# PEER experts of a two-layer trunk on one Trainium2 core: expert rows gathered as 32 slots of four tokens, and summed on TensorE in four column groups

## The edit

Slots are regrouped. A gather still brings 128 rows of 8 KB, but now 32 slots of four tokens: with the token's number written as 32 a + 4 r + g, gather (r, q, a) puts slot 32 q + s of token 32 a + 4 r + g on partition 32 g + s. There are 10 row buffers instead of 8, and a batch is four gathers (a = 0 to 3).

- `PERM` (PE, then `permuted` on DVE): expert numbers and gates, computed a token to a partition as before, are brought into the new order by 32 matmuls of 32 columns into PSUM, and 48 (tile 0) or 40 (tiles 1 and 2) small DVE operations out of it. The gathers of a tile start behind it (`routed`).
- `SPREAD`: for each (r, a) the four tokens' vectors are copied onto 32 partitions each, by 8 matmuls with N = 512 (two halves c of the row, four column groups g) and two ACT copies into one of five buffers `spread_h`. Tile 0, which is gathered in two halves, has 64 of them, tiles 1 and 2 have 32 each.
- `DOTS`: DVE multiplies a row buffer's `u` half with the spread vectors and sums, one instruction for each gather, four in a row.
- `SUM`: ACT takes the gelu of the batch's four columns at once, DVE multiplies with the gates into a narrow matrix Z, and PE adds up the weighted rows: 8 matmuls with N = 512 (two halves c, four column groups a), accumulating over the tile's 32 batches in PSUM banks 6 and 7. Their end (`v_done`) frees the batch's four row buffers.
- Routing of the next tile is cut into 18 pieces, one behind each batch from the third on; the gates and `PERM` of the next tile follow at batches 21 and 23.
- `OUT`: DVE scales both PSUM halves by the residual gate and adds them to the tokens.
- Tile 0's queries are now computed whole, ahead of its scores; ACT takes all 16 query results of tiles 1 and 2, ahead of tile 0's exponential. The routing of tile 0 is done whole before its first gather.
- The hardware loop over layers, and those over trips, are gone: the program is written out.

```diff
+ACC = (6, 7)
+BATCH = 4
+NB = SLOTS // BATCH
+NH = 5
+ROWS = 10
...
+def gather_order(t):
+
+    halves = [(0, 1), (2, 3)] if t == 0 else [(0, 1, 2, 3)]
+    return [(r, q, a) for qs in halves for r in range(8) for q in qs for a in range(4)]
...
+ROUTE_FIRST, ROUTE_PIECES = 2, 19
+
+
+def expert_order():
+
+    yield "ROUTE", 0, None
+    yield "PERM", 0, None
+    for t in range(T):
+        quads, first, last = spreads(t)
+        for u in range(len(quads)):
+            if first[u] < BATCH:
+                yield "SPREAD", t, u
+        for b in range(NB):
+            yield "DOTS", t, b
+            for u in range(len(quads)):
+                if first[u] // BATCH == b + 1:
+                    yield "SPREAD", t, u
+            yield "SUM", t, b
+            if t < T - 1:
+                if b < 2:
+                    yield "SCORES", t + 1, 2 * b
+                    yield "SCORES", t + 1, 2 * b + 1
+                elif b - ROUTE_FIRST < ROUTE_PIECES:
+                    yield "PIECE", t + 1, b - ROUTE_FIRST
+                elif b == ROUTE_FIRST + ROUTE_PIECES:
+                    yield "GATES", t + 1, None
+                elif b == ROUTE_FIRST + ROUTE_PIECES + 2:
+                    yield "PERM", t + 1, None
+        yield "OUT", t, None
...
-                            pool.wait_ge(S["slot_done"], i * (2 * U) + (t * SLOTS + r * U + k + 1))
-                            pass_wait(r * U + k)
-                            nc.gpsimd.indirect_dma_start(row(k), None, io["experts"],
-                                                         bass.IndirectOffsetOnAxis(ap=stage[:, r, k:k + 1], axis=0))\
-                                .then_inc(K.gathered[k], 16)
...
+                    if own >= ROWS:
+                        pool.wait_ge(S["v_done"], (own - ROWS) // BATCH + 1)
+                    nc.gpsimd.indirect_dma_start(row(k), None, io["experts"],
+                                                 bass.IndirectOffsetOnAxis(ap=ei[:, t % 2, n:n + 1], axis=0))\
+                        .then_inc(K.gathered[k], 16)
...
-                        nc.scalar.activation(gel[:, r, k:k + 1], dots[:, r, k:k + 1], ACT.Gelu).then_inc(S["gelu_done"], 1)
...
+            for m in range(16):
...
+                if step == "SPREAD":
...
+                    if n_use >= NH:
+                        act.wait_ge(S["dot_done"], use_last(n_use - NH) + 1)
+                    for c in range(2):
+                        name = ("spread", t, u, c)
+                        K.wait_full(act, name)
+                        K.took(nc.scalar.copy(spread_h[:, n_use % NH, c * 512:(c + 1) * 512], K.bank(name)[:, :]), name)
...
+                    nc.scalar.activation(gel[:, j % 2, :], dots[:, j % 2, :], ACT.Gelu).then_inc(S["gelu_done"], 1)
...
+                if step == "PERM":
+                    name = ("perm", t)
+                    pe.wait_ge(S["perm_in"], t + 1)
+                    K.wait_bank(pe, name)
+                    for v, src in enumerate((e1, ex.rearrange("p a b -> p (a b)"))):
+                        for g in range(4):
+                            sel = K.ident.rearrange("p (n g) -> p g n", g=4)[:, g, :]
+                            for q in range(4):
+                                mm = nc.tensor.matmul(K.bank(name)[32 * g:32 * g + 32, v * P + 32 * q:v * P + 32 * q + 32],
+                                                      src[:, 32 * q:32 * q + 32], sel, start=True, stop=True)
...
+                    tok = 32 * a + 4 * r
+                    for c in range(2):
+                        name = ("spread", t, i, c)
+                        K.wait_bank(pe, name)
+                        for g in range(4):
+                            mm = nc.tensor.matmul(K.bank(name)[32 * g:32 * g + 32, :], K.ident[:, tok + g:tok + g + 1].to_broadcast([P, 32]),
+                                                  K.h2(t)[:, c * 512:(c + 1) * 512], start=True, stop=True)
...
+                    pe.wait_ge(S["z_ready"], j + 1)
+                    for c in range(2):
+                        for a in range(BATCH):
+                            n = BATCH * i + a
+                            r = gather_order(t)[n][0]
+                            rw = row((base + t * SLOTS + n) % ROWS)
+                            mm = nc.tensor.matmul(K.ps[ACC[c]][32 * a:32 * a + 32, :], Z[:, j % 2, a, 28 - 4 * r:60 - 4 * r],
+                                                  rw[:, D + c * 512:D + (c + 1) * 512], start=i == 0, stop=i == NB - 1)
+                    mm.then_inc(S["v_done"], 1)
...
-                nc.vector.tensor_tensor_reduce(out=junk, in0=row(k)[:, 0:D], in1=K.h2(t), scale=1.0, scalar=0.0,
-                                               op0=ALU.mult, op1=ALU.add, accum_out=dots[:, r, k:k + 1]).then_inc(S["dot_done"], 1)
...
-                nc.vector.scalar_tensor_tensor(out=acc, in0=row(k)[:, D:2 * D], scalar=wgt[:, r, k:k + 1], in1=acc,
-                                               op0=ALU.mult, op1=ALU.add).then_inc(S["slot_done"], 1)
...
+            def permuted(t):
...
+                for qs in ([(0, 2), (2, 4)] if t == 0 else [(0, 4)]):
+                    w = (qs[1] - qs[0]) * 32
+                    for v in range(2):
+                        src = b[:, v * P + qs[0] * 32:v * P + qs[1] * 32].rearrange("p (q a r) -> p r q a", a=4, r=8)
+                        if v == 0:
+                            dst = ei[:, t % 2, n:n + w].rearrange("p (r q a) -> p r q a", r=8, a=4)
+                            for r in range(8):
+                                steps(nc.vector.tensor_copy(dst[:, r], src[:, r]))
+                        else:
+                            dst = gpm[:, t % 2, n:n + w, :].rearrange("p (r q a) m -> p r q a m", r=8, a=4)
+                            for r in range(8):
+                                for q in range(qs[1] - qs[0]):
+                                    ins = nc.vector.tensor_tensor(dst[:, r, q], src[:, r, q].unsqueeze(2).to_broadcast([P, 4, 4]),
+                                                                  masks.unsqueeze(1).to_broadcast([P, 4, 4]), ALU.mult)
...
+                if step == "DOTS":
...
+                        landed(dve, t, n)
+                        K.wait_taken(dve, ("spread", t, u, 1))
+                        if j >= 2 and a == 0:
+                            dve.wait_ge(S["gelu_done"], j - 1)
...
+                        nc.vector.tensor_tensor_reduce(out=U_rows, in0=U_rows, in1=spread_h[:, n_use % NH, :], scale=1.0, scalar=0.0,
+                                                       op0=ALU.mult, op1=ALU.add, accum_out=dots[:, j % 2, a:a + 1]).then_inc(S["dot_done"], 1)
+                if step == "SUM":
+                    j = t * NB + i
...
+                    dve.wait_ge(S["gelu_done"], j + 1)
...
+                    nc.vector.tensor_tensor(Z[:, j % 2, :, 28:32], gel[:, j % 2, :].unsqueeze(2).to_broadcast([P, BATCH, 4]),
+                                            gpm[:, t % 2, BATCH * i:BATCH * i + BATCH, :], ALU.mult).then_inc(S["z_ready"], 1)
...
-    with nc.Fori(0, DEPTH) as l:
+    for l in range(DEPTH):```

Lines of the new program: 1807 queries of tile 0, 1795 scores, 1819 queries of tiles 1 and 2, 1835 `PERM`, 1845 `SPREAD`, 1862 the sum over weighted rows, 2012 the dot, 2021 Z, 1742 the gather.

PE at the beginning of the experts, before. 1723 is tile 0's queries (four chunks of 32 matmuls), 1709 its scores:

```order
L1723 MATMUL bank<-hT,arena 128x128 [waits dve_took,weights_landed2,act_took]
L1723 MATMUL bank<-hT,arena 128x128 x31
L1723 MATMUL bank<-hT,arena 128x128 [waits dve_took,weights_landed0]
L1723 MATMUL bank<-hT,arena 128x128 x31
L1709 MATMUL bank<-arena 128x128 [waits dve_took,act_took,key_loads]
L1709 MATMUL bank<-arena 128x128 x3
L1709 MATMUL bank<-arena 128x128 [waits dve_took]
L1709 MATMUL bank<-arena 128x128 x3
L1723 MATMUL bank<-hT,arena 128x128 [waits dve_took,weights_landed1]
```

More of the change, by code:

```diff
@@ L255, in plan @@
         G.add(("n2", 0, c), "act")
[L256 to L261 removed]
+    for c in range(4):
+        G.add(("pq0", c), "act")
+        use(("big", W_PQ + c), ("pq0", c))
+    for c in range(4):
+        G.add(("ps", 0, c), "act")
     for t in (1, 2):
@@ new lines, in spread_of @@
+def spread_of(t):
+    quads, first, last = spreads(t)
+    out = []
+    for n, (r, q, a) in enumerate(gather_order(t)):
+        out.append(max(u for u in range(len(quads)) if quads[u] == (r, a) and first[u] <= n))
+    return out
+ROUTE_FIRST, ROUTE_PIECES = 2, 19
[3 more added lines that the diff above has]
+    for t in range(T):
+        quads, first, last = spreads(t)
+        for u in range(len(quads)):
[18 more added lines that the diff above has]
+        yield "OUT", t, None
@@ L323, in __init__ @@
         self.one = self.C[:, C_EPS + 1:C_EPS + 2]
-        gather = [f"rows_landed{s}" for s in range(8)]
+        gather = [f"rows_landed{s}" for s in range(ROWS)]
         self.gathered = [nc.alloc_semaphore(n) for n in gather]
@@ L1872, in slots @@
```

(17 more changed lines are left out.)

417 lines of the change are left out of this document (231 added, 186 removed).

## The computation

```python
def peer(h, w_q, keys, u, v):
    ...
        q = (hb @ w_q).reshape(PEER_BLOCK, PEER_HEADS, 2, PEER_DQ // 2)
        s = jnp.einsum('thid,ikd->thik', q, keys).astype(jnp.float32)
        s1, i1 = lax.top_k(s[:, :, 0], PEER_TOPK)
        s2, i2 = lax.top_k(s[:, :, 1], PEER_TOPK)
        cand = (s1[..., :, None] + s2[..., None, :]).reshape(PEER_BLOCK, PEER_HEADS, PEER_TOPK * PEER_TOPK)
        sc, ci = lax.top_k(cand, PEER_TOPK)
        e = (jnp.take_along_axis(i1, ci // PEER_TOPK, axis=-1) * N_KEYS
             + jnp.take_along_axis(i2, ci % PEER_TOPK, axis=-1))
        g = jax.nn.softmax(sc, axis=-1)
        act = jax.nn.gelu(jnp.einsum('thkd,td->thk', u[e], hb).astype(jnp.float32), approximate=False) * g
        return jnp.einsum('thk,thkd->td', act.astype(hb.dtype), v[e])
```

## The kernel as it stood

| | |
|---|---|
| median of 3 runs | 3953.36 us (3953.31 to 3953.59) |
| profiled execution, span | 3956.1 us |
| experts of layer 0, from tile 0's routing to the last addition | 832.3 to 1973.9 us |
| DVE busy, whole program | 3006.5 us (76%) |
| POOL busy | 1801.3 us (46%) |
| PE busy | 1703.3 us (43%) |
| ACT busy | 885.6 us (22%) |
| gathers | 768, 805 MB, 50.4% of 16 DMA engines over the span |

### Profiler output for the unedited kernel

The page is one execution under the profiler, slowest core; times in us unless marked ns, Lnnn a source line. Parts: engine busy times, 40 slices in busy tenths (PEclk is TensorE's granted clock), DMA queues, the critical chain, the costliest instruction groups (busy, mean ns, idle before and its releaser), DMA issues. The chain is left out here.

```text
span 3956.1 us, 31699 instructions
## 1 busy us (share of the span) xinstructions
PE 1703.3 (43%) x8186; PEld 1110.0 (28%) x8186; DVE 3006.5 (76%) x5489; ACT 885.6 (22%) x2552; POOL 1801.3 (46%) x1722
## 2 busy tenths in 40 slices
PE   6999899992000000000089999999910000000000
PEld 3556755572000000000045577555810000000000
DVE  1316995169999999999913249951799999999998
ACT  1114312012222222222211143120122222222222
POOL 0000400007767686799700004000178676867996
PEclk9999999996555555555589988999965555555555
DMA  5231332238888898999842313222398898989998
GB/s 209 93 122 47 126 117 85 107 140 340 361 339 358 337 387 341 365 414 413 358 195 85 143 54 122 92 85 107 145 356 365 342 362 337 389 341 364 411 415 343
DMA packets 130705, 1000.21 MB, mean 253 GB/s; under 512 B 14961, under 2 KB 16305, under 8 KB 21501
## 3 DMA queue, kind: packets, MB, share of 16 engines
q0 software_dynamic: 110592, 805.36, 50.4%
q1 hardware_dynamic: 19968, 193.12, 12.9%
HBM read 994.51 MB, written 3.90 MB: 252 GB/s over the span
## 5 line engine op out<-in xcount | busy, mean ns | idle before, releaser
L1662 POOL DMA_INDIRECT arena<-in_experts_dram,arena x768 | 1310.7, 1707 | 116.5 <-issue 13.4
L1858 DVE SCALAR_TENSOR_TENSOR arena<-arena 128x1024 f32<-128x1024 f32 x768 | 983.3, 1280 | 7.5 <-ACT arena L1697 3.4
L1851 DVE CUSTOM_DVE_ANT_0 arena<-arena,hn 128x1024 f32<-128x1024 f32 x512 | 624.7, 1220 | 30.3 <-DMA arena<-in_experts_dram,arena 16.2
L521 PE MATMUL bank<-arena,st 128*2 128x128 f32 x1536 | 56.8, 311 | 1095.4 <-DMA arena<-in_w_big_dram 1091.2
L1641 POOL TENSOR_TENSOR arena<-arena 128x1 f32<-128x1 f32 x768 | 354.3, 461 | 378.4 <-DVE arena L1858 312.0
L1695 ACT ACTIVATE arena<-arena 128x1 f32<-128x1 f32 x768 | 155.6, 203 | 1565.4 <-DVE arena L1851 1565.1
L521 PEld LDWEIGHTS bank<-arena,st 128*2 128x2 f32 x1536 | 42.0, 95 | 1108.0 <-issue 1089.5
L660 DVE SCALAR_TENSOR_TENSOR arena<-arena,vec 128x399 f32<-128x399 f32 (+1 forms) x576 | 322.5, 637 | 0.0
L1851 DVE CUSTOM_DVE_ANT_0 arena<-arena 128x1024 f32<-128x1024 f32 x256 | 311.6, 1217 | 5.3 <-DVE arena L1827 2.1
L710 PE MATMUL bank<-hT,arena 128*128 128x384 f32 x896 | 289.3, 486 | 0.0
L1643 POOL MEMSET arena<- 128x1 f32 x2 | 0.2, 98 | 628.0 <-POOLq L1374 628.0
(11 more groups left out here) (248 smaller groups left out, 2996.5 us busy)
## 6 DMA issues: line engine op xcount, KB each, us to landing
arena<-in_w_big_dram SPq DMA_DIRECT2D x80, 2048.0 KB, 7.9
arena<-in_experts_dram,arena POOLq DMA_INDIRECT x768, 8.7
arena<-mod_scratch SPq DMA_DIRECT2D x8, 1024.0 KB, 11.0
arena<-in_w_uq_dram SPq DMA_DIRECT2D x6, 768.0 KB, 4.4
arena<-in_w_ukv_dram SPq DMA_DIRECT2D x2, 1024.0 KB, 4.7
arena<-in_h0T_dram SPq DMA_DIRECT2D x2, 1024.0 KB, 5.0
out_new_state_dram<-arena SPq DMA_DIRECT2D x8, 256.0 KB, 2.7
x<-in_x_dram SPq DMA_DIRECT2D x1, 1536.0 KB
```

The costliest lines, as they stand in the source:

```text
L521: mm = K.nc.tensor.matmul(K.bank(("mod", n))[32 * j:32 * j + 2, 0:P], K.cT[:, k, :], w[:, k, j * P:(j + 1) * P], start=k == 0, stop=k == K ...
L1662: nc.gpsimd.indirect_dma_start(row(k), None, io["experts"], bass.IndirectOffsetOnAxis(ap=stage[:, r, k:k + 1], axis=0))\
L1851: nc.vector.tensor_tensor_reduce(out=junk, in0=row(k)[:, 0:D], in1=K.h2(t), scale=1.0, scalar=0.0, op0=ALU.mult, op1=ALU.add, accum_out=do ...
L1858: nc.vector.scalar_tensor_tensor(out=acc, in0=row(k)[:, D:2 * D], scalar=wgt[:, r, k:k + 1], in1=acc, op0=ALU.mult, op1=ALU.add).then_inc( ...
```

## A guess before measuring

DVE was taken as the bound, with transfers close behind; layer 0 summed to 928 + 979 + 10 + 7 = 1924 us, 50 less, 100 for both layers, so 3853 us; range 3775 to 4060 (the forecast's own 3773 to 3957).

## Timing with the edit

The kernel now needs 3.3% less time.

The changed kernel takes 3824.4 us (median of four runs, 3817.4 to 3826.2) against 3953.5 for the kernel before: ratio 0.9668, 95% interval 0.9657 to 0.9679. That is 129 us less, where 100 were forecast. The profiled execution has a span of 3824.4 us; in layer 0 the experts now go from the queries at 815.76 to the last addition at 1910.85, 1095 us, where before they took 1161 (812.72 to 1973.9).

A forecast was written before the change was run, and what follows sets the result against it.

The forecast's parts named there:

- The bound: In the experts before, DVE bounds at 2.35 us a slot; transfers stand close behind at 2.49 to 2.61 us a gather.
- The sum: Layer 0's experts end at 928 + 979 + 10 + 7 = 1924 us, against 1973.9 before: 50 us less.
- The start: Before layer 0's first gather: scores behind all queries, routing, gates and PERM; first issue at 925 us, data from 928.
- The gather: In each layer's experts, 384 gathers bound by DMA take 2.55 us each, 979 us.
- The gaps: At the two tile changes of layer 0, PERM and a tile's end stop DVE: 5 us each, 10 us.
- DVE has slack: In a batch of four gathers, DVE needs 5.5 to 8.8 us against 10.2 us of DMA.
- SPREAD and SUM: On PE, each takes 1.73 us at full clock (388 us a layer), 3.13 at half (701), hidden under DMA.
- Half clock, the first rival: PE's bursts stay at clock 0.50 and SPREADs stand ahead of SUMs: 128 us a layer lost, 4110 us; chance 0.14.
- The chain of 15.2 us: In tiles 1 and 2 at half clock, landing to new data behind four SPREADs takes 15.2 us, using up the ring's 15.3.
- The ring, the second rival: At full clock, ten rows just fail to cover batch boundaries, 1 to 2 us each: 3910 to 4010 us; chance 0.14.
- No overlap: PE's column groups do not run side by side: 1548 us of PE a layer, not 388; 4945 us; chance 0.06.
- Layers written out: Writing out the loop over layers costs or gains 0 us.

The follow-up runs named there:

- half_add: The kernel before with each slot's weighted addition made on columns 0 to 511 only: 3791.5 us, ratio 0.9587.
- no_overlap: The kernel after with all four matmuls of each SPREAD and SUM written to PSUM partitions 0 to 31 instead of four groups of 32: 5397 us (one run).

## Review

### Why the prediction was right, and where not

- **The bound: right.** DVE first, the transfers right behind; `half_add` shows it on the kernel before, and the kernel after runs at DMA 0.99 to 1.00.
- **The sum, from the queries of layer 0 on:** forecast 115 us to the first data, 979 + 10 for the gathers, 7 for the tail: 1111. Measured 104.6, 981.7 and 8.8: 1095. The 16 us twice are the 32 between 3856 and 3824. The start, the gather and the gaps were off, and the tail by 2 us:
  - *The start, 11 us too long.* The 48 small operations ahead of the first gather take 4.1 us, not 10; PERM 2.3, not 4; data move 1.8 us after an issue, not 3; the gates are done some 2 us earlier. I had priced chains of tiny operations at the whole duration of a single one, but eight of them in a row take 0.68 us, 85 ns each.
  - *The gather, 2.49 and not 2.55 us:* 23 us too much. I had taken the mean of the windows of the earlier trace rows; the one with 402, at a share of 1.00, does not come back in the full stretches of the kernel after, and why it was slow is not shown. The page of the Trainium skill that was weighed (DMA: Bandwidth & Descriptors, Anatomy of one DMA) has 436 GB/s; 421 lies between it and the value that I took.
  - *The gaps and what else lies above the best rate, 27 and not 10 us,* and mostly not where I put them. At a tile's end, near 1245 and 1565, nothing is lost (422 GB/s from 1240 to 1260 and from 1560 to 1580). Behind PERM, which I had counted in, some is (318 GB/s from 1190 to 1200). The most lies beside and behind the long routing pieces (256 GB/s from 1150 to 1160). The step that failed is "DVE has slack": 58.8 us over 18 pieces is 3.3 us on average, but four pieces take 8.5, and 8.5 + 5.5 is more than the 10.2 us of a batch.
  The last two cancel but for some 7 us. Of the 16 us 11 are the start's, some 7 these, less 2 for the tail; that the gather and the gaps cancel so far is luck.
- **SPREAD and SUM:** 1.73 us forecast at full clock, 1.91 and 1.92 measured; 3.13 at half, 3.1 to 3.6 measured. `no_overlap` confirms the division by four (3.6).
- **Half clock, the first rival:** its condition came true in part, its price did not. In tile 2, PE:

```profile
1706.62 1.92 PE L1862 MATMUL bank<-arena 128*32 128x512 f32 x16 [1.03 <-DVE arena L2021]
1714.15 3.22 PE L1862 MATMUL bank<-arena 128*32 128x512 f32 x16 [5.61 <-DVE arena L2021]
1724.10 3.36 PE L1862 MATMUL bank<-arena 128*32 128x512 f32 x16 [6.73 <-DVE arena L2021]
1734.04 3.51 PE L1862 MATMUL bank<-arena 128*32 128x512 f32 x16 [6.58 <-DVE arena L2021]
1737.38 7.04 PE L1845 MATMUL bank<-hn,consts 128*32 128x512 f32 x64
```

  and three windows inside these (clock is the third number from the end):

```profile
1706.70:1708.40 1.70, 1.70 (x16) 0.34 (x16) 1.70 (x3) 0.00 (x0) 0.00 (x0) 1.00 1.02 424
...
1734.10:1737.40 3.30, 3.30 (x20) 0.75 (x24) 1.36 (x3) 0.00 (x0) 0.00 (x0) 0.52 1.01 420
1737.50:1744.30 6.80, 6.80 (x68) 1.67 (x56) 3.47 (x6) 3.85 (x7) 4.90 (x4) 1.00 1.01 416
```

  After 5.6 to 6.7 us without work a SUM takes 3.2 to 3.5 us, at a granted clock of 0.52 in the last of them, near half; after 1.03 us it takes 1.92 at 1.00. So far the rule of the Trainium skill (TensorE: Matmul & The Clock Gate, Why this matters for your kernels) agrees. But the four SPREADs follow a SUM with no pause, are granted 1.00 and take 7.04, not 12.5, and the SUM behind such SPREADs is at 1.00 too (1706.62). The chain of 15.2 us never formed, and tile 2 (1570 to 1860) runs at 421 GB/s with a mean clock of 0.70.
- **The ring, the second rival:** its mechanism is real, its size was overdrawn. Eight rows show how near it was: with them the ratio is 0.9930, and the whole gain but some 28 us is gone.
- **No overlap:** excluded; and dearer than priced (5397, not 4945), since the waiting for Z (170 us a layer) comes on top, and a SUM takes 7.51 us, not 6.91.
- **Layers written out:** 6 us, not 0.
- **What would show it:** the DMA share and the dots' waiting held. DVE is busy 62% in the window above, not about 70. "16 records of 1862 in about 1.8 us" held only for the SUMs at full clock; the average is 3.02. "400 GB/s in every slice" failed in three slices in which gathers run throughout (383, 385, 383), the first gather came at 918.6, not 925, and the experts end at 1910.85, not 1924. Two of the signs of being wrong appeared, the half clock in the tiles and POOL waiting for a SUM with a dip in DMA, this beside long pieces and PERM and not at every fourth batch.

### What to carry to other kernels

Where a second limit stands right behind the first, size a change by the second: here 492 us taken from DVE in a layer bought 66. A ring has to cover the longest single hold-up of its consumer, not only the mean load; list the longest pieces and compare each with the ring's slack. When work is moved out of one wait's way, look which other instruction now stands behind it on the same engine.

### What was not expected of the hardware

- Indirect gathers of 128 rows of 8 KB hold 421 to 422 GB/s over a whole tile without routing; the first packet moves 1.8 us after the issue.
- Four f32 matmuls with N = 512 in four column groups run 3.6 times as fast as in one.
- Eight copies of 128 x 8 from PSUM in a row take 0.68 us on DVE.
- A gather's issue on POOL takes 0.94 us at the median, where it took 1.84 before. `half_add`, which differs from the kernel before only in the length of DVE's weighted additions, has 1.31 at the median, 0.53 less, as much as each addition lost; in its tile 2, where most issues lie beside a dot and no addition, the median is 0.96. This points to the additions and not to the dots; how they draw the issue out is not shown.

```profile
L1662 POOL DMA_INDIRECT arena<-in_experts_dram,arena x768: 953/1307/1991, 863.2 to 3755.8; - x192
```
